# Weight slots inside a dead activation tensor, opened part by part, in a hybrid decoder block

### Which function is being tuned?

```python
def reference(x, attn_norm, w_in, ...):
    h = rms_norm(x, attn_norm[l])
    p = jnp.einsum('bsd,de->bse', h, w_in[l])
    q, k, v, g, f_low, x_lru, lru_gate, gate_a, gate_b = jnp.split(p, splits, axis=-1)
    ...
    o = gla_chunked(q, k, v, gk)                    # 4 heads, chunks of 64 tokens
    o = rms_norm(o, gla_onorm[l]) * jax.nn.silu(g)
    y_a = jnp.einsum('bse,ed->bsd', o, gla_wo[l])
    xc = causal_dwconv(x_lru, lru_conv_w[l], lru_conv_b[l])
    hl = rg_lru(xc, lru_wa[l], lru_ba[l], lru_wx[l], lru_bx[l], lru_a_param[l])
    y_b = jnp.einsum('bse,ed->bsd', hl * jax.nn.gelu(lru_gate), lru_wo[l])
    merged = jax.nn.sigmoid(gate_a) * y_a + jax.nn.sigmoid(gate_b) * y_b
    x = x + jnp.einsum('bsd,de->bse', merged, w_out[l])
    h = rms_norm(x, ffn_norm[l])
    u = causal_dwconv(jnp.einsum('bsd,df->bsf', h, ffn_wup[l]), ffn_conv_w[l], ffn_conv_b[l])
    u_gate, u_val = jnp.split(u, 2, axis=-1)
    x = x + jnp.einsum('bsf,fd->bsd', jax.nn.gelu(u_gate) * u_val, ffn_wdown[l])
    return rms_norm(x, final_norm)
```

### Which lines change?

Before, four of the seven slots in `h` counted as free when the last `xp` product had ended, and three when the gates product of the last LRU block (`gates 4`, further on in the order) had ended. Now all seven count as free at the last `xp` product, and the queue waits for them one at a time: step k of that product (k = 0 to 6) increments a new semaphore `h_free` when its matmuls are done, and the slot with index 5 + k waits for the value k + 1. Since `raw_ring` works from this table, the slots of all later loads are given out anew. The own-token projections `WO1` and `GB2` change places in TensorE's order, and so in the order of the loads.

```diff
--- before.py
+++ after.py
@@ -83,7 +83,7 @@
 
 
 PE_ORDER = """xp1 LG0 at G3 G6 xp6 G4 ot G5 LG1 LG2 G7 ssq xp7 LG3 LG4 xp8 gates7 LG5 LG6 LG7 gates6 LG8 LG9 LG10 xp2 gates1 GA0 xp0
-GA1 xp9 gates2 xp5 gates0 GA2 GA3 GA4 xp3 GA5 GA6 GA7 gates5 xp4 GB0 GB1 WO0 WO1 GB2 gates3 YA0 WO2 gates4 GB3 WO3 GB4
+GA1 xp9 gates2 xp5 gates0 GA2 GA3 GA4 xp3 GA5 GA6 GA7 gates5 xp4 GB0 GB1 WO0 GB2 WO1 gates3 YA0 WO2 gates4 GB3 WO3 GB4
 GB5 WO4 WO5 YA1 YA2 GB6 WO6 GB7 YA3 YA4 YA5 WO7"""
 
 
@@ -185,12 +185,13 @@
 GX = GW + 2 * BREST
 
 
-RAW_SLOTS = [("raw", None)] * 3 + [("spare", U["V", KD - 1])] * 2 + [("h", U["xp", XP_LAST])] * 4 + [("h", U["gates", BLOCK_ORDER[-1]])] * 3
+RAW_SLOTS = [("raw", None)] * 3 + [("spare", U["V", KD - 1])] * 2 + [("h", U["xp", XP_LAST])] * 7
 RAW_SLOTS += [(at, U["YC", 2]) for at in (0, 4096, 8192, 12288)]
 RAW_SLOTS += [(28672, U["xp", 10]), (47168, U["xp", 10])]
 EARLY_SLOTS = (len(RAW_SLOTS) - 2, len(RAW_SLOTS) - 1)
 RAW_SLOTS += [(at, U["YC", 2]) for at in (45312, 49408, 53504, 57600, 61696, 65792, 69888, 73984)]
 RAW = len(RAW_SLOTS)
+FIRST_H = [at for at, _ in RAW_SLOTS].index("h")
 
 
 def taken_at(u):
@@ -444,6 +445,7 @@
     ms_ready, rs0_ready, rs_ready = ({n: sem(f"{what}_{n}") for n in ("x", "c", "o", "x2", "y")}
                                      for what in ("ms_ready", "rs0_ready", "rs_ready"))
     col_total = sem("col_total")
+    h_free = sem("h_free")
     xg_rounded, xg_split, xl_scaled = sem("xg_rounded"), sem("xg_split"), sem("xl_scaled")
     xl_done, xl_stored, xr_ready = sem("xl_done"), sem("xl_stored"), sem("xr_ready")
     soft_ready = sem("soft_ready")
@@ -579,7 +581,11 @@
                     sp.wait_ge(unit_done, before + 1)
                 elif RAW_SLOTS[SLOT[u]][1] is not None:
 
-                    sp.wait_ge(unit_done, RAW_SLOTS[SLOT[u]][1] + 1)
+                    if RAW_SLOTS[SLOT[u]][0] == "h":
+
+                        sp.wait_ge(h_free, SLOT[u] - FIRST_H + 1)
+                    else:
+                        sp.wait_ge(unit_done, RAW_SLOTS[SLOT[u]][1] + 1)
                     if SLOT[u] in EARLY_SLOTS:
                         sp.wait_ge(hw_ready, 1)
                         sp.wait_ge(rs_ready["x"], 2)
@@ -1427,6 +1433,8 @@
                     for half in range(2):
                         last = product(ps[:, half, :], *weights(U[step], k * P), *hx(k, L0 + half * HALF, HALF),
                                        k == 0, k == KD - 1)
+                    if t == XP_LAST and k < KD - 1:
+                        last.then_inc(h_free, 1)
                 last.then_inc(unit_done, 1)
 
             def window_product(bank, u, at, x_part, start, stop):
```

### Where does the old version spend its time?

How to read it: one execution, slowest core, us unless ns; L and a number is a source line. 1 busy time by engine, 2 the same in 40 slices (tenths; PEclk the granted TensorE clock), 3 DMA queues, 4 the chain that set the end, 5 groups by cost and what they waited for, 6 DMA issues and landing times.

```text
span 595.8 us, 8816 instructions; the slowest of 8 cores (580.7 to 595.8 us)
## 1 busy us (share of the span) xinstructions
PE 562.3 (94%) x3441; PEld 486.1 (82%) x3441; DVE 375.2 (63%) x613; ACT 282.5 (47%) x393; POOL 44.3 (7%) x93
## 2 busy tenths in 40 slices
PE   3999899999999999999999999899879999999995
PEld 3867479787778898798887887789779999999994
DVE  2985662416875447475989779684912377777775
ACT  4955731316431251385664737447502355444444
POOL 5240000001000003020101111001000000000000
PEclk9997999999999999999999999999979999999998
DMA  6805018612344254266324263629999999999910
GB/s 191 281 6 177 1 58 243 229 35 71 116 134 164 83 148 128 101 202 183 96 91 114 69 183 109 251 94 324 215 282 333 336 332 336 328 292 339 371 42 35
DMA packets 40526, 106.15 MB, mean 178 GB/s; under 512 B 9523, under 2 KB 15155, under 8 KB 40486
## 3 DMA queue, kind: packets, MB, share of 16 engines
q1 hardware_dynamic: 37094, 97.97, 50.6%
q0 software_dynamic: 3392, 7.62, 5.5%
HBM read 98.50 MB, written 0.52 MB: 166 GB/s over the span
## 4 chain that ended last, share of the span: by engine, by line
PE 75%; DVE 8%; DMA 7%; ACT 5%; issue 3%; SPq 2%; DVEq 0%; ACTq 0%
PE ps L1434 30%; PE ps L1400 13%; PE ps L1402 12%; PE ps L1401 12%; DMA w_raw<-wts 4%; DMA x_T<-xT 2%; PE ps L1638 1%; DVE w_lo L1028 1%; DVE conv L1158 1%; PE ps L1661 1%; DVE x_sq L1074 1%; PE ps L1650 1%; DMA w_raw<-xrow 1%; PE ps L1732 1%; ACT la L926 1%
## 5 line engine op out<-in xcount | busy, mean ns | idle before, releaser
L764 ACT ACTIVATE w_hi<-w_raw 128x1024 fp32r<-128x1024 f32 (+1 forms) x54 | 54.1, 1006 | 84.3 <-PE ps L1402 69.5
L1434 PEld LDWEIGHTS ps<-h,w_raw 128*128 128x128 f32 x768 | 89.2, 190 | 1.8
L1434 PE MATMUL ps<-h,w_raw 128*128 128x130 f32 x768 | 89.5, 274 | 0.0
L1434 PEld LDWEIGHTS ps<-hw,w_raw 128*128 128x128 f32 x688 | 80.1, 192 | 4.0 <-issue 2.0
L1434 PE MATMUL ps<-hw,w_raw 128*128 128x130 f32 x688 | 81.4, 276 | 1.8 <-DMA w_raw<-wts 1.8
L1028 DVE TENSOR_TENSOR w_lo<-w_raw,w_hi 128x1024 fp32r<-128x1024 f32 x46 | 55.9, 1223 | 31.7 <-ACT w_hi L764 31.6
L1400 PE MATMUL ps<-h,w_hi 128*128 128x512 f32 x176 | 70.4, 400 | 0.0
L1401 PE MATMUL ps<-h,w_hi 128*128 128x512 f32 x176 | 69.4, 394 | 0.0
L1402 PE MATMUL ps<-h,w_lo 128*128 128x512 f32 x176 | 69.2, 393 | 0.0
L1158 DVE SCALAR_TENSOR_TENSOR conv<-x_at,prm,conv 128x1023 f32<-128x1023 f32 (+2 forms) x33 | 42.3, 1282 | 1.9 <-ACT conv L865 1.1
L1400 PE MATMUL ps<-w_hi,h 128*128 128x512 f32 x72 | 31.2, 433 | 9.3 <-DVE w_lo L1056 9.3
(11 more groups left out here) (293 smaller groups left out, 1058.1 us busy)
## 6 DMA issues: line engine op xcount, KB each, us to landing
w_raw<-wts SPq DMA_DIRECT2D x157, 512.0 KB, 16.6
x_T<-xT SPq DMA_DIRECT2D x7, 513.0 KB, 13.4
w_raw<-xrow SPq DMA_DIRECT2D x7, 512.0 KB, 5.8
stack<-xc_hi POOLq DMA_DIRECT2D x16, 160.0 KB, 3.2
w_raw<-wts SPq DMA_DIRECT2D x11, 128.0 KB, 10.2
w_raw<-wts SPq DMA_DIRECT2D x32, 40.0 KB
stack<-xc_lo POOLq DMA_DIRECT2D x8, 160.0 KB, 4.9
rest_r<-mixed POOLq DMA_DIRECT2D x8, 160.0 KB, 3.0
```

What stands on the lines that cost most here:

```text
L764: fn(hi, raw(v), ACT.Copy).then_inc(w_rounded, 1)
L1434: return mm(ps[:, bank, 0:W], raw(u)[:, at:at + P], x_part, start=start, stop=stop)
```

### What were the times without the change?

| what | value |
|---|---|
| time, median of 3 runs | 594.1 us (593.82 to 594.58) |
| the profiled execution, its own time | 597.54 us |
| span of the profiled (slowest) core, core 0 | 595.8 us |
| spans of the other cores | 580.7 to 591.7 us |
| PE busy | 562.3 us (94%) |
| DVE busy | 375.2 us (63%) |
| ACT busy | 282.5 us (47%) |
| chain that ended last, by engine | PE 75%, DVE 8%, DMA 7%, ACT 5% |
| weights and inputs moved | 106.15 MB, mean 178 GB/s |

### What was expected?

TensorE, nearly gapless, bounds the kernel, with 7.4 us of waits for weights as the limit. Three units take out 5.9 us of queue, of which about 4 us was expected: 590.0 us, range 587.2 to 593.0 us.

### What happened to the run time?

The edit saved 0.87% of the run time.

| | before | after |
|---|---|---|
| time, median of 6 runs each | 594.3 us | 591.0 us |
| ratio after / before | | 0.9913, 95% interval 0.9884 to 0.9942 |
| spans of the eight cores | 580.7 to 595.8 us | 580.4 to 588.8 us |
| PE busy on the slowest core | 562.3 us (94%) | 557.8 us (95%) |
| TensorE waits for weights, 370 to 470 us, summed over 8 cores | 23.2 us | 8.8 us |

The ratio leaves out two disturbed runs of after, which stand 3% and 12% above the others and lie in its median. By the ratio the gain is 0.87%, some 5 us (3.4 to 6.9 us by its interval); the plain means without these two are 594.2 and 590.1 us, 4.0 us apart. The profile of after is that of core 4, the slowest there. The last two rows of the table are taken from the timelines: from the start of the last matmul of `gates 4` to the start of the first matmul of `OUT`.

What follows compares the result with a forecast made beforehand.

Steps and rivals of the forecast that it cites:

- What bounds the kernel: TensorE runs nearly without a gap; the end follows the landing of weights ahead of and in the LRU output product.
- The size: Crowded stretch, 425 to 441 us: three units, 1.57 MB at 266 GB/s, take out 5.9 us; about 4 us expected.
- That only part of the 7.4 us would come: Mostly 423 to 440 us: slots still free one by one, the three came free there before too; about 4 us expected.
- The first four units up to 4.3 us sooner: At the last input product, where the queue waited 4.3 us: first four loads into h go out up to that much sooner.
- The swap brings nothing: Behind the last input product: TensorE's 2.2 us standstill ends with VectorE's drain of a bank, needed in either order.
- The way to the other side: Later loads wait for later-used units, or gates' small moves are crowded out: TensorE stands 2 us more, 596 us; slower 0.09.

### Why was the prediction right?

**Main cause.** The in-order load queue stood 16.2 to 17.2 us on every core for the raw slot of the last gates unit, with the DMA idle for 9.6 us of them on the slowest core, just ahead of a stretch in which the DMA could not keep up (from 405 to 425 us it moved 268 GB/s on that core and was busy throughout, and from 423 us on TensorE waited for weights). Counting three more slots in `h` as free at the last LRU input product puts three units (1.57 MB) ahead of that wait. With that table entry alone, no opening by parts and no swap, the kernel took 0.9936 and 0.9929 of the time before in two series, against 0.9913 for the whole change. With the whole change, but these three loads held until the split of the last gates unit, it took 0.9999, and TensorE's waits for weights over the eight cores were 22.8 us, as before (23.2 us), and not 8.8 us. So bytes that cross early are the cause, and not the other slots that later loads get.

**What bounds the kernel: right.** The prediction said that TensorE runs nearly without a gap and that the time follows the landing of the weights ahead of and in the LRU output product. From the first product with w_out (`OUT`) to the end nearly all cores took 144.7 to 145.0 us before and after (the extremes are 145.7 and 146.1 us), so that what was won ahead of it reached the end nearly in full. The stretch from the last gates product to `OUT` fell from 40.6 to 37.7 us in the mean of the cores; it was 37.2 to 37.7 us in the four profiles with the gain and 39.8 to 40.8 us in the four without. On the longest core it fell from 46.5 to 41.2 us, and that these 5.3 us are near the gain in the time (4 to 5 us) is luck: the longest core had 42.1 us with the loads held back, without a gain, and 43.1 us in the change without the swap, with the whole gain.

**The size: right, with a bound put too low.** The prediction took three units at 266 GB/s, 5.9 us, against 7.4 us of waits as the most that could be won, expected 4 us, and gave 590.0 us; the ratio of 0.9913 is about 5 us, the means are 4.0 us apart, and the median was 591.0 us. The gain stayed below that bound, but the bound leaves out what waits do to the clock. No core took less than 36.0 us for the stretch that took core 0 46.5 us before: 10.5 us more, of which 6.7 us are waits for weights. Behind the waits the granted clock was 0.50 and 0.52 from 440 to 446 us, which is the 1.2 GHz level, and 28 matmuls took 6.15 us that take 3.39 us on the slowest core after the change, at full clock: 2.8 us more. Ahead of the fall TensorE had been busy for 1.27 of the 5 us from 435 to 440 us. The last 1.0 us of the 10.5 us was not traced. The Trainium skill ("TensorE: Matmul & The Clock Gate", Part 1: The HAM clock gate) says that the array's clock falls to 1.2 GHz when it has been idle; these rows agree. So a microsecond of starvation that is taken away here can bring more than a microsecond.

**That only part of the 7.4 us would come: right in size, one of its reasons wrong.** After the change 3.8 us of waits for weights were left on the slowest core. The prediction gave two reasons: the queue still waits for slots that TensorE frees one by one, and the three slots came free there before too. The first does not describe the crowded stretch: slots held the queue of the slowest core up to 412 us, but from there to 438 us it stood in its own issues, one after the other without a gap, one of which lasted 7.42 us while the DMA was busy throughout. That shrank with the bytes in the way (3.85 us at most on the slowest core after), but the last partial unit of the output product still needed 12.0 us (13.7 us before) from issue to landing.

**The first four units up to 4.3 us sooner: right as an event, worth nothing by itself.** The 4.3 us wait of the queue for the last input product shrank (to 0.4 us on the slowest core), but with the opening by parts alone the queue only stood 19.5 to 21.1 us instead of 16.2 to 17.2 us for the split, and the kernel took 0.9998 of the time. The prediction named this as a part of the gain, beside the three units, without saying that the next closed slot takes it back. On top of seven slots the parts measured 0.16% faster, within the intervals: not decided.

**The swap brings nothing: right, for the reason given.** Alone it took 0.9990 of the time, interval 0.9972 to 1.0007. TensorE stands 2.1 us behind the third projection in either order, until VectorE drains a bank (the line that drains `tb`).

**The way to the other side did not come.** It was that the new allotment makes a load wait for a unit used later than the table thinks, or that the loads crowd out the small moves of the gates' parts. A slot that is freed later than the table thinks was there before the change (the last gates unit, counted as taken right after the last input product and really split some 16 us later), and the change puts three loads ahead of it; it did not make another. The last gates product came 399.6 to 404.8 us from the start of the cores after and 400.0 to 404.6 us before, 0.5 us later in the mean, which leaves little room for a cost of crowding.

### What carries over to other kernels?

In an in-order load queue a slot that opens late costs all loads behind it: look for a stretch where the DMA stands idle just ahead of one where TensorE waits for loads, and for what the queue waits there; any buffer that is dead by then, given to the loads ahead of that wait, moves bytes from the crowded stretch into the idle one. Opening buffers earlier is worth nothing while the next closed slot holds the queue anyway. To tell bytes moved early from a better allotment of slots, keep the new allotment and hold the early loads back: if the gain goes, it was the bytes.

### What did the runs show of the hardware?

**Waits that cost more than themselves.** Other cores show it as well: before the change core 2 ran at 0.63 and 0.52 of the clock from 422 to 430 us, around and behind a wait of 4.9 us for weights (it ended at 424.8 us), and its stretch from gates to `OUT` was 8.6 us over the floor of 36.0 us with 5.6 us of waits in it.

**A load queue that stands in its own issues.** An issue of 192 KB that lasts 7.42 us, from 412.54 us on in core 0 before, falls into a stretch in which the DMA had no time left (its busy share is shown as 1.03 from 412.5 to 423 us, at 220 GB/s); at 398.9 us one of the same size took 0.59 us. The longest single issue of the load queue from 400 to 423 us, in the mean of the eight cores, was 5.2 us before, 4.9 us with the parts alone, 5.9 us with the swap alone and 5.5 us with the three loads held back, and 2.4 to 2.7 us in the four profiles with the gain; before, the four slow cores had 5.6 to 7.4 us and the others 3.3 to 3.9 us. What holds such an issue is not shown. The load queue can thus be late with no slot in its way.

**A small load that takes much of the DMA's time.** The load of `xw` (520 KB, in rows of 520 bytes, issued by GpSimd at 404 to 410 us) falls into the crowded stretch. The queues of core 4 after the change, 405 to 425 us (packets, MB, share of the 16 engines' time), and of core 0 before:

```profile
q1 hardware_dynamic: 1600, 3.68, 57.2%
q0 software_dynamic: 272, 0.86, 42.8%
```

```profile
q1 hardware_dynamic: 1753, 4.44, 65.8%
q0 software_dynamic: 287, 0.90, 34.4%
```

q0, which holds this load and the small moves of the gates' parts, took 42.8% of the time for 0.86 MB, 3.2 times as much for a byte as q1 (0.498 against 0.155 of the time per MB). On core 1 before, the first of all to end, q0 took 16.7% for 0.86 MB. No run moved this load elsewhere, so what it costs is not shown.

**Cores differ more than the change brings, two by two.** With the same program the spans before ran from 580.7 to 595.8 us. TensorE's waits for weights on cores 0 to 7 were 6.7, 0, 5.6, 0.6, 4.5, 0, 0.8 and 5.0 us before, and 0, 3.3, 1.0, 0, 3.0, 0, 1.0 and 0.5 us after: before the change one core of each pair of neighbours (0 and 1, 2 and 3, ...) waited for 4.5 us or more and the other for less than 1 us, and in the pairs 0 and 1 and 6 and 7 it was the other core after it. Over the 32 executions of the kernel before that the ratios of the experiments rest on, the spans of two neighbours go against each other (correlations of -0.44 to -0.68 in the four pairs; of any other two cores, -0.24 to 0.25). In single profiles of kernels as slow as before it is less plain: with the three loads held back cores 0 and 1 waited 3.9 us each. Core 1 before moved 349 GB/s from 418 to 431 us, and core 0 before 380 GB/s from 552 to 564 us. The Trainium skill ("HBM Reference", Specifications (TRN2)) says that two cores share the bandwidth of a memory domain, with about 358 GB/s each when both stream. The first of these rates agrees; the second is above the share, as an uneven split would be, or a neighbour that asks for less. The pairs are what such sharing would look like, but no run here kept a neighbour quiet, so the cause is not shown. The time is that of the slowest core, so that a change which takes away waits for weights acts on the cores that have them: the fastest core, 580.7 us before and 580.4 us after, gained nothing.
